# Attention units in threes on TensorE: transposes of three units, then scores of three units

### What is the reference?

```python
def moba_attend(q, k_all, v_all, pos0):
    ...
    k_mean = jnp.mean(kb.astype(jnp.float32), axis=3)
    gate = jnp.einsum('bhtd,bhnd->bhtn', qh.astype(jnp.float32), k_mean)
    _, sel = lax.top_k(gate, n_sel)
    ...
        logits = (jnp.einsum('bhqd,bhqrsd->bhqrs', qi.astype(jnp.float32), kg.astype(jnp.float32)) * scale
                  - slopes[:, None, None, None] * dist.astype(jnp.float32))
        logits = jnp.where(allowed, logits, NEG_INF)
        p = jax.nn.softmax(logits.reshape(bsz, h, qc, r * MOBA_BLOCK), axis=-1).reshape(logits.shape)
        return jnp.einsum('bhqrs,bhqrsd->bhqd', p, vg.astype(jnp.float32)).astype(q.dtype)
```

### Which lines change?

The first three units are transposed ahead in place of two. At every third unit TensorE then transposes the next three units and, after them, does the scores of the present three. The buffers, the other engines and the places of the other work stay as they were; groups of three no longer begin at the same places in every sample, since 16 is not a multiple of 3.

```diff
-            transpose(0)
-            transpose(1)
+            for x in range(3):
+                transpose(x)
             for b in range(NB + 2):
                 for u in range(UNITS):
                     n = b * UNITS + u
-                    if n < ALL and u % 2 == 0:
-                        for x in (n + 2, n + 3):
-                            if x < ALL:
-                                transpose(x)
-                        for x in (n, n + 1):
+                    if n < ALL and n % 3 == 0:
+                        for x in range(n + 3, min(n + 6, ALL)):
+                            transpose(x)
+                        for x in range(n, min(n + 3, ALL)):
                             score(x)
                     if b == 0 and u in PROMPT:
                         prompt(PROMPT[u])
```

### What did one profiled run look like?

How to read it: one execution, slowest core, us unless ns; L and a number is a source line. 1 busy time by engine, 2 the same in 40 slices (tenths; PEclk the granted TensorE clock), 3 DMA queues, 4 the chain that set the end, 5 groups by cost and what they waited for, 6 DMA issues and landing times.

```text
span 1189.6 us, 19995 instructions
## 1 busy us (share of the span) xinstructions
PE 1093.2 (92%) x6991; PEld 986.7 (83%) x6991; DVE 692.3 (58%) x1190; ACT 557.7 (47%) x882; POOL 287.1 (24%) x271
## 2 busy tenths in 40 slices
PE   6999969876899999897999999979999799999996
PEld 5999868755566666586999999969999699999995
DVE  4843544556776777646666663355564666665344
ACT  3337511245667766536444443354334744444324
POOL 8400123411666767433000000212003300000111
PEclk9989969979999999898999999999999899999998
DMA  7424200175899887542444433434445244444321
GB/s 228 153 99 147 72 0 1 45 234 182 303 303 308 306 294 274 180 164 81 144 144 141 141 141 125 157 119 141 142 142 151 72 141 141 143 155 162 132 86 45
DMA packets 120881, 182.58 MB, mean 153 GB/s; under 512 B 6224, under 2 KB 61615, under 8 KB 120750
## 3 DMA queue, kind: packets, MB, share of 16 engines
q1 hardware_dynamic: 118402, 174.61, 44.1%
q0 software_dynamic: 2416, 7.16, 2.1%
HBM read 176.12 MB, written 5.63 MB: 153 GB/s over the span
## 4 chain that ended last, share of the span: by engine, by line
PE 80%; DVE 10%; ACT 5%; issue 2%; DMA 1%; POOL 1%; SPq 0%; ACTq 0%; DVEq 0%; POOLq 0%
PE bank L1676 74%; PE bank L1974 4%; DVE kTl L1124 2%; ACT hi L725 1%; DVE xres L1124 1%; DMA raw<-w_in_mix 1%; DVE lo L1117 1%; ACT xres L1009 1%; PE bank L2092 0%; POOL xl L676 0%; DVE sbias L1421 0%; DVE gs L1417 0%; DVE sbias L1412 0%; PE bank L2161 0%; ACT kTh L725 0%
## 5 line engine op out<-in xcount | busy, mean ns | idle before, releaser
L1676 PE MATMUL bank<-xh,hi 128*128 128x320 f32 x1184 | 373.5, 315 | 28.7 <-POOL xl L676 24.0
L1676 PE MATMUL bank<-xl,hi 128*128 128x320 f32 x1184 | 371.3, 314 | 0.0
L1676 PE MATMUL bank<-xh,lo 128*128 128x320 f32 x1184 | 370.8, 313 | 0.0
L1117 DVE TENSOR_TENSOR lo<-raw,hi 128x2048 fp32r<-128x2048 f32 x102 | 240.6, 2359 | 191.4 <-ACT hi L725 191.4
L725 ACT ACTIVATE hi<-raw 128x2048 fp32r (+2 forms) x112 | 205.4, 1834 | 112.6 <-PE bank L1676 110.2
L1676 PEld LDWEIGHTS bank<-xh,hi 128*128 128x128 f32 x1184 | 227.3, 192 | 31.6 <-issue 28.4
L1676 PEld LDWEIGHTS bank<-xl,hi 128*128 128x128 f32 x1184 | 227.4, 192 | 0.1
L1676 PEld LDWEIGHTS bank<-xh,lo 128*128 128x128 f32 x1184 | 227.3, 192 | 0.0
L1676 PE MATMUL bank<-hh,hi 128*128 128x320 f32 x416 | 129.3, 311 | 1.3 <-DVE hraw L1124 1.3
L1676 PE MATMUL bank<-hh,lo 128*128 128x320 f32 x416 | 128.4, 309 | 0.0
L1676 PE MATMUL bank<-hl,hi 128*128 128x320 f32 x416 | 128.4, 309 | 0.0
(11 more groups left out here) (394 smaller groups left out, 1541.8 us busy)
## 6 DMA issues: line engine op xcount, KB each, us to landing
raw<-w_up SPq DMA_DIRECT2D x44, 1024.0 KB
kring<-cache_k SPq DMA_DIRECT2D x88, 256.0 KB, 3.6
vring<-cache_v SPq DMA_DIRECT2D x88, 256.0 KB, 4.8
raw<-w_down SPq DMA_DIRECT2D x8, 2048.0 KB
raw<-w_in_mix SPq DMA_DIRECT2D x6, 2048.0 KB
raw<-cache_k SPq DMA_DIRECT2D x40, 256.0 KB, 3.5
raw<-cache_v SPq DMA_DIRECT2D x40, 256.0 KB, 4.9
raw<-w_in_sc SPq DMA_DIRECT2D x8, 1024.0 KB
```

Source lines behind the costliest of these rows:

```text
L1117: dve.tensor_tensor(lo[:, p], weight(n)[:, :, 256 * p:256 * p + 256], hi[:, p], ALU.subtract)\
L1676: return pe.matmul(out, lhsT, rhs, start=start, stop=stop, **kw)
```

### How fast was the old version?

| what | value |
|---|---|
| median of 3 runs | 1192.31 us (1190.45 to 1195.57) |
| profiled execution: time, span | 1191.3 us, 1189.6 us |
| granted TensorE clock, mean | 0.954 of full speed |
| TensorE matmul busy (PE) | 1093.2 us, 92% |
| VectorE busy (DVE) | 692.3 us, 58% |
| ScalarE busy (ACT) | 557.7 us, 47% |
| key transpositions (L1974) | first 243.9 us, last 477.9 us |

### What was predicted before the run?

The prediction took TensorE to bound the attention stage. Waits in the loop (+17 us), turns of a sample (+7) and fewer switches (-3) summed to about +21 us, for 1213 us, range 1197 to 1232.

### Faster or slower?

Slower: a run takes 3.9% more time than it did.

The change made the kernel slower: 1237.49 us (1235.94 to 1243.12) against 1191.73 us, a ratio of 1.0389 with a 95% interval of 1.0360 to 1.0417, so +46 us. The span of the profiled execution is 1235.6 us against 1189.6.

A forecast was written before the change was run, and what follows sets the result against it.

The forecast's parts named there:

- TensorE's own time: TensorE's work in the attention stage: no work is removed, and the sum has no term for longer busy time.
- the turn of a sample: Where VectorE puts other operations between the subtractions: 1 us more wait estimated, seven times, +7 us.
- The ring of waits: Loop of score, copies, subtraction, transposition in each group: TensorE waits 0.8 us in about half of 43 groups, +17 us.
- Fewer switches between scores and transpositions: On TensorE in attention: 64 groups become 43, a switch costs at most 0.15 us, so -3 us.
- What follows the attention starts later by as much: After the attention stage: work there starts later by the sum of about +21 us.

### Why was the prediction wrong in size, and right in kind?

The forecast was +21 us, for 1213 us with a range up to 1232; the kernel took 1237.49 us, +46. The direction and the mechanism hold, but three terms of the sum do not: TensorE's own time was put at nothing and grew by 15.5 us, the turn of a sample cost about 1.9 us in place of 1, and a gain of 3 us was not seen.

**The main cause.** A unit's keys go from TensorE (transposition into a bank) to ScalarE (copy into a buffer), to VectorE (subtraction, which frees the bank) and back to TensorE (score, which frees the buffer). A group is now as large as the number of PSUM banks and of buffers, three, and all transpositions of the next group stand ahead of the scores of the present one. The last of them needs the bank of the last unit of the present group, so it waits until VectorE has subtracted that unit, and the scores wait behind it; the copies of the next units wait in turn for those scores, as each needs a buffer that a score gives free. TensorE's waits for subtractions went from 19.9 to 50.3 us, of which 49.0 us, in 43 waits, stand ahead of transpositions. Three runs show it. With the third transposition of each group put behind the scores and nothing else changed the kernel took 1209.19 us: 28 of the 46 us were back. With five buffers in place of three for 110 of the 128 units it took 1220.68 us: 17 were back. And the order of the kernel before, in twos, instruction for instruction, with two banks and two buffers lost as much as the change, 1240.77 us; with only the banks cut to two it took 1201.14 us, with only the buffers 1207.72 us. The edit of the transposition and the five buffers were not run together, so that the two make up the whole loss is not shown.

**The ring of waits, forecast at 0.8 us in half of the groups.** The ring is there, and its sum away from the turn of a sample came out about right. In the sample from 408.94 to 443.80 us the waits there were 0.55, 0.57 and 0.60 us, 1.7 us, where the forecast makes 2.1 (0.8 us in half of 5.3 groups); in six successive samples it was 1.7 to 2.2 us. That agreement is in part luck: a wait was expected where one values product falls in a group and hardly any where two do, but of the 11.7 us in these six samples 6.2 lie in groups with two. After the scores from 396.65 us, for instance, come two values products, and the next transpositions still waited 0.81 and 1.13 us (at 403.69 and 405.47).

**The turn of a sample, forecast at 1 us more each time.** This term was too small. VectorE does bias, maxima, ranks and shifts there, between subtractions. Before, scores, transpositions and scores waited 0.78, 0.16 and 0.70 us in such a turn, 1.64 us in all:

```profile
432.97 0.47 PE L1676 MATMUL bank<-kTh,qp 128*128 128x512 f32 x1 [0.78 <-DVE kTl L1124]
...
435.19 0.66 PE L1974 MATMUL bank<-ident,kring 128*128 128x128 f32 x4 [0.16 <-DVE kTl L1124]
...
437.01 0.48 PE L1676 MATMUL bank<-kTh,qp 128*128 128x512 f32 x1 [0.70 <-DVE kTl L1124]
```

After, in the turn from 429 us, the transpositions waited 1.85, 1.07 and 1.62 us, 4.54 in all: +2.9 us. That is the dearest kind of turn, since the groups stand elsewhere in each sample: in six successive turns they waited 4.56, 2.02, 3.72, 4.54, 2.01 and 3.72 us, where six turns before have 1.46 to 1.64. That is 1.9 us more on average, and about 13 us in seven turns (an estimate) where the forecast had 7. I had counted the added operations once and left out that the ring is closed at just this place: while TensorE waits for a subtraction queued behind VectorE's other work, no score runs, so no buffer comes free, and ScalarE has nothing to copy (3.93 us idle before its copy at 431.14). The backlog is not worked off meanwhile.

**TensorE's own time, forecast as unchanged.** This term was missing, and it is the largest of the three. The prediction summed waits only and said that no work is removed; but the same 1216 matmuls of the stage were busy 226.5 us in place of 211.1, +15.5 us. Two things in the trace lengthen them. The granted clock fell: from 429 to 443 us it was 0.76, and after the waits of 1.07 and 1.62 us two successive score products came 0.43 us apart where they had come 0.23 us apart at 430.65. There, from 436.6 to 442.5 us, the granted clock was 0.50, the lower of its two levels, 1.2 GHz in place of 2.4; before, the clock was 1.00 through every sample from 305 to 470 us. And a row that a wait breaks in two is busy longer: eight transpositions in a row took 1.03 us (at 427.04), two fours with a wait between them 0.60 and 0.63 (at 432.75 and 434.42). The clock's share can be bounded by an estimate: a mean of 0.92 over the stage's 283.1 us is 45 us at the lower level, 0.96 over 238.7 us is 19 us, and half of the 26 us more, 13 us, is the most that the lower clock can have added. The Trainium skill, "TensorE: Matmul & The Clock Gate", section "A second HAM failure mode: psum-queue depth-cycling", tells of a kernel that cycled through PSUM banks and idled briefly between groups of matmuls, so often that the clock swung between its two levels; this trace agrees, with 0.94 from 305 to 470 us against 1.00 before.

**Is the clock the cause, then, and not the waits?** Not as the main cause: the estimate leaves it 13 of the 46 us at most. The order of the kernel before, with two banks and two buffers, lost 49 us at a granted clock of 0.96 in the stage, the same as before, with TensorE idle for 64.0 us in place of 27.7. And in the kernel after, the sample from 339.89 to 372.92 us ran at a clock of 1.00, with TensorE idle for 4.16 us in place of 1.64, and took 33.03 us in place of 27.68 (with 166 matmuls in it in place of 154). With six more transpositions of the identity in each group, which fill part of the waits, the granted clock was back at 0.99 from 305 to 470 us and the kernel still took 1235.44 us; but of the 27 us of added work only 17 replaced idle time, so the clock's own share of the 15.5 us is not isolated by it.

**Fewer switches between scores and transpositions, forecast at 3 us back.** No run shows this gain: every kernel in threes stayed at 1209 us or more. It may be there under the waits; it was not measured alone.

**What follows the attention starts later by as much.** Right: 44.4 of the 46 us lie in the attention stage.

The other reasons that were tried do not carry the loss. Groups of three that begin at the same places in each sample took 1229.07 us, still +38. Moving ScalarE's roundings of values to later places, so that none of them waits for a product of the same group, took away 13 us of its waits between 305 and 470 us and left the time at 1237.63 us.

### What carries over to other kernels?

When work goes round several engines through n banks and n buffers, as here, a batch on one engine should stay smaller than n, or the last item of the batch waits for the whole ring: here twos with three banks and buffers ran at 1192 us, twos with two of both at 1241 and threes with three at 1237. If a batch must be as large, put the operation that needs the last bank behind the work that releases it; that alone gave back 28 us. In the sum for such a change, count the turn of the stage where another engine has a backlog by itself, and give TensorE's own time a term, 15.5 us here, for the clock that it can lose and the rows of matmuls that are broken up when waits come often.

### What did the runs show of the hardware that I had not expected?

The granted clock fell although TensorE never stood idle long in one piece: the longest of the 43 waits was 2.3 us. From 429 to 443 us it was busy 10.39 of 14 us, and the clock averaged 0.76. The sum of the waits does not tell how far it falls: with two banks and two buffers in the old order the transpositions waited longer in all, 54.3 us against 49.0, but in 75 pieces of 0.72 us on average in place of 43 of 1.14, and from 305 to 470 us the clock was 0.99 there and 0.94 here. With about 27 us of added work in the stage the clock rose from 0.94 to 0.99 and the time did not rise, 1235.44 us against 1237.49: some 17 us of that work went into idle time, and the rest was about made up by the higher clock.
